# Gate/up weights in contiguous quarters, and three 64-slot blocks at the end of the routed expert stage

## The edit

The gate and up buffers become four contiguous quarters, each written by one transfer in which every partition takes one unbroken run of 8 x 352 elements; the product reads 352 contiguous columns. Hidden columns then stand in another order, and the one transpose of a group (L1688) becomes sixteen smaller ones that put the 32-column pieces into the partition quarters where the down product looks for them. The router finds the experts whose last block would hold 64 tokens or fewer, in order of their number; the last block of the first three of them is taken out of the loop and runs as one of three static blocks of two groups (64 slots) after it. These three blocks always run: where fewer than three such experts exist, a static block has no tokens but fetches weights and computes all the same. The rest of the blocks, now `nbig`, stay in the loop with three groups each. What is left out below are waits and counters rewritten to match, and the same unrolling on ScalarE.

```diff
--- before.py
+++ after.py
@@ -81,6 +81,8 @@
 GW, DW = FE // 4, D // 4
 CAP, NG, GS = 96, 3, 32
 NBLK = 14
+NLAST, NGL = 3, 2
+NGRP = NBLK * NG + NLAST * NGL
...
-        gbuf = place("gbuf", [P, NT, FE], F32, o_arena)
-        ubuf = place("ubuf", [P, NT, FE], F32, o_arena + NT * FE * 4)
+        gbuf = place("gbuf", [P, 4, NT, GW], F32, o_arena)
+        ubuf = place("ubuf", [P, 4, NT, GW], F32, o_arena + NT * FE * 4)
...
             def fetch_gate(ex):
 
                 for q in range(4):
-                    e.dma_start(gbuf[:, :, q * GW:(q + 1) * GW], moe[ex * MPER + 2 * q].rearrange(
-                        "p (k f) -> p k f", f=GW)).then_inc(g_landed, 16)
+                    e.dma_start(gbuf[:, q, :, :].rearrange("p k f -> p (k f)"), moe[ex * MPER + 2 * q]
+                                ).then_inc(g_landed, 16)
...
-            nblk = e.value_load(nbi[0:1, 0:1], min_val=NE, max_val=NBLK)
-            with e.Fori(1, nblk) as b:
+            nbig = e.value_load(nbi[0:1, 0:1], min_val=NE - NLAST, max_val=NBLK)
+            with e.Fori(1, nbig) as b:
                 ex = e.value_load(ebi[0:1, bass.ds(b, 1)], min_val=0, max_val=NE - 1)
                 e.wait_ge(m_done, b * 9 - 6)
                 fetch_gate(ex)
                 e.wait_ge(m_done, b * 9 - 3)
                 fetch_up(ex)
                 e.wait_ge(m_done, b * 9)
+                fetch_down(ex)
+            past = e.value_load(nbi[0:1, 1:2], min_val=NE - NLAST - 1, max_val=NBLK - 1)
+            for i in range(NLAST):
+                ex = e.value_load(ebi[0:1, NBLK + i:NBLK + i + 1], min_val=0, max_val=NE - 1)
+                free = (3, 6, 9) if i == 0 else (9 + 6 * i - 4, 9 + 6 * i - 2, 9 + 6 * i)
+                e.wait_ge(m_done, past * 9 + free[0])
+                fetch_gate(ex)
+                e.wait_ge(m_done, past * 9 + free[1])
+                fetch_up(ex)
+                e.wait_ge(m_done, past * 9 + free[2])
                 fetch_down(ex)
...
-            def pick(n):
+            def pick(n, groups):
 
                 e.wait_ge(now_ready, n + 1)
                 e.sem_inc(now_seen, 1)
-                for g in range(NG):
+                for g in range(groups):
                     e.indirect_dma_start(out=picked[:, g, :], out_offset=None, in_=rows_d[:, :],
                                          in_offset=bass.IndirectOffsetOnAxis(ap=now[:, g:g + 1], axis=0)
                                          ).then_inc(picked_landed, 16)
 
...
+            pick(0, NG)
...
+            nbig = e.value_load(nbi[0:1, 0:1], min_val=NE - NLAST, max_val=NBLK)
+            with e.Fori(0, nbig) as b:
+                pick(b + 1, NG)
+            for i in range(1, NLAST):
+                pick(nbig + i, NGL)
...
-            def scatter(n, h):
+            def scatter(n, h, groups):
 
                 e.wait_ge(acc_done, n * 8 + 4 * (h + 2))
-                for g in range(NG):
+                for g in range(groups):
                     for j in range(4):
                         mm = e.matmul(ps[4 + j][:, 0:T], y[32 * j:32 * j + 32, g, h * P:(h + 1) * P],
-                                      wt[32 * j:32 * j + 32, g, :], start=g == 0, stop=g == NG - 1)
-                        if g == NG - 1:
+                                      wt[32 * j:32 * j + 32, g, :], start=g == 0, stop=g == groups - 1)
+                        if g == groups - 1:
                             mm.then_inc(sc_done, 1)
...
-            def across(buf, k, j):
-                return buf[:, k, :].rearrange("p (f j c) -> p j f c", j=4, c=32)[:, j]
 
             def product(buf, g):
 
                 for k in range(NT):
                     for j in range(4):
-                        mm = e.matmul(ps[g][32 * j:32 * j + 32, 0:GW].rearrange("p (f c) -> p f c", c=32),
-                                      xg[:, g, k, :], across(buf, k, j), start=k == 0, stop=k == NT - 1)
+                        mm = e.matmul(ps[g][32 * j:32 * j + 32, 0:GW], xg[:, g, k, :], buf[:, j, k, :],
+                                      start=k == 0, stop=k == NT - 1)
                 mm.then_inc(m_done, 1)
 
-            def expert(b):
-                e.wait_ge(g_landed, b * 64 + 64)
-                for g in range(NG):
-                    e.wait_ge(y_ready, b * 3 + (g + 1))
-                    e.wait_ge(xs_ready, b * 3 + 3)
+            def expert(n, tokens, groups, done, before, ready):
...
+                e.wait_ge(g_landed, n * 64 + 64)
+                for g in range(groups):
+                    e.wait_ge(y_ready, before + (g + 1))
+                    e.wait_ge(xs_ready, tokens)
                     product(gbuf, g)
                     if g < 2:
                         if g == 0:
-                            e.wait_ge(y_ready, b * 3 + 3)
-                            e.wait_ge(wt_ready, b + 1)
-                        scatter(b, g)
-                e.wait_ge(u_landed, b * 64 + 64)
-                for g in range(NG):
-                    e.wait_ge(gsil_ready, b * 3 + (g + 1))
+                            e.wait_ge(y_ready, before + ready)
+                            e.wait_ge(wt_ready, n + 1)
+                        scatter(n, g, ready)
+                e.wait_ge(u_landed, n * 64 + 64)
+                for g in range(groups):
+                    e.wait_ge(gsil_ready, done + (g + 1))
                     product(ubuf, g)
-                e.wait_ge(d_landed, b * 64 + 64)
-                for g in range(NG):
-                    e.wait_ge(hT_ready, b * 3 + (g + 4))
+                e.wait_ge(d_landed, n * 64 + 64)
+                for g in range(groups):
+                    e.wait_ge(hT_ready, done + (g + 4))
                     for f in range(NFE):
                         for j in range(4):
...
-                expert(b)
-            expert(last)
-            nblk = last + 1
-            e.wait_ge(y_ready, nblk * 3 + 3)
-            e.wait_ge(wt_ready, nblk + 1)
-            scatter(nblk, 0)
-            scatter(nblk, 1)
-            e.wait_ge(acc_done, nblk * 8 + 16)
+            with e.Fori(0, nbig) as b:
+                expert(b, b * 3 + 3, NG, b * 3, b * 3, NG)
+            expert(nbig, nbig * 3 + 3, NGL, nbig * 3, nbig * 3, NG)
+            for i in range(1, NLAST):
+                expert(nbig + i, nbig * 3 + (3 + 2 * i), NGL, nbig * 3 + 2 * i, nbig * 3 + (1 + 2 * i), NGL)
+            end = nbig + NLAST
+            e.wait_ge(y_ready, nbig * 3 + (3 + 2 * NLAST))
+            e.wait_ge(wt_ready, end + 1)
+            scatter(end, 0, NGL)
+            scatter(end, 1, NGL)
+            e.wait_ge(acc_done, end * 8 + 16)
...
+            sq8 = lambda ap: ap.rearrange("p (e j) -> p e j", j=NE)
+            by_e = lambda ap: ap.unsqueeze(1).broadcast_to([P, NE, NE])
+            row8 = lambda ap: ap.unsqueeze(1).broadcast_to([P, 3, NE])
+            small_, nsm, fin, big, cut, move = (R(R_S + 8 * q, 8) for q in range(1, 7))
+            nbigf = R(R_S + 56, 1)
+            link(e.scalar_tensor_tensor(out=small_, in0=blocks, scalar=-float(CAP), in1=held, op0=ALU.mult, op1=ALU.add))
+            link(e.scalar_tensor_tensor(out=small_, in0=small_, scalar=float(NGL * GS - CAP), in1=R(R_S, 8), op0=ALU.is_le,
+                                        op1=ALU.mult))
+            link(e.tensor_tensor(sq8(R(R_A, 64)), by_e(small_), sq8(before), ALU.mult))
+            link(e.tensor_reduce(nsm, sq8(R(R_A, 64)), AX.X, ALU.add))
+            link(e.scalar_tensor_tensor(out=fin, in0=nsm, scalar=float(NLAST), in1=small_, op0=ALU.is_lt, op1=ALU.mult))
+            link(e.tensor_tensor(big, blocks, fin, ALU.subtract))
+            link(e.tensor_tensor(sq8(R(R_A, 64)), by_e(big), sq8(before), ALU.mult))
+            e.tensor_reduce(nbigf, big, AX.X, ALU.add)
+            e.tensor_scalar(cut, big, float(CAP), None, ALU.mult)
+            link(e.tensor_reduce(R(R_BASE, 8), sq8(R(R_A, 64)), AX.X, ALU.add))
+            e.tensor_tensor(move, R(R_BASE, 8), big, ALU.add)
             link(e.tensor_scalar(R(R_BASE, 8), R(R_BASE, 8), float(CAP), None, ALU.mult))
+            link(e.tensor_scalar(move, move, nbigf, -float(CAP), ALU.subtract, ALU.mult))
+            link(e.scalar_tensor_tensor(out=move, in0=nsm, scalar=float(NGL * GS), in1=move, op0=ALU.mult, op1=ALU.add))
+            link(e.tensor_tensor(move, move, fin, ALU.mult))
 
             slot = R(R_C, 24)
-            link(e.tensor_tensor(S3(slot), S3(R(R_N + 8, 24)), R(R_BASE, 8).unsqueeze(1).broadcast_to([P, 3, NE]),
-                                 ALU.add))
+            rank = S3(R(R_N + 8, 24))
+            e.tensor_tensor(S3(slot), rank, row8(R(R_BASE, 8)), ALU.add)
+            link(e.tensor_tensor(rank, rank, row8(cut), ALU.is_ge))
+            link(e.tensor_tensor(rank, rank, row8(move), ALU.mult))
+            link(e.tensor_tensor(S3(slot), S3(slot), rank, ALU.add))
             link(e.scalar_tensor_tensor(out=slot, in0=slot, scalar=1.0, in1=sel, op0=ALU.add, op1=ALU.mult))
             val = lambda n: R(R_V + 3 * n, 3)
```

(156 more changed lines are left out.)

## What the kernel has to compute

```python
logits = xt @ wr + br;  probs = softmax(logits)
topv, topi = lax.top_k(probs, 2);  topv = topv / sum(topv)
comb = jnp.sum(one_hot(topi, 8) * topv[..., None], axis=1)
for e in range(8):
    out = out + comb[:, e:e + 1] * ((silu(xt @ wg[e]) * (xt @ wu[e])) @ wd[e])
```

## The kernel as it stood

| | |
|---|---|
| median of three runs | 1434.41 us |
| span of the profiled execution | 1428.8 us |
| its own granted TensorE clock, mean | 0.967 |
| PE busy | 1331.4 us (93%) |
| DVE busy | 758.0 us (53%) |
| DMA moved | 332.45 MB, mean 233 GB/s |
| gate, up, down products (L888, L888, L912) | 135.8, 129.4, 129.9 us busy |
| groups gathered (L610) | 27 |
| gate transfers issued (L486) | 36 |

### Profiler output for the unedited kernel

One profiled execution on the slowest core, in us unless ns is written; L12 is line 12 of the kernel. 1 busy time (PEld: TensorE's weight loads), 2 busy tenths in 40 slices (PEclk: granted clock), 3 DMA queues, 4 the chain that ended last, 5 costly groups with the idle time before them and its releaser, 6 DMA issues.

```text
span 1428.8 us, 30075 instructions
## 1 busy us (share of the span) xinstructions
PE 1331.4 (93%) x12904; PEld 1042.0 (73%) x12904; DVE 758.0 (53%) x1543; ACT 427.6 (30%) x700; POOL 406.4 (28%) x193
## 2 busy tenths in 40 slices
PE   4999999998899999989999699977999999999995
PEld 2799898887799999988999688964544554455543
DVE  2499998394344444356999856752232213221223
ACT  3333474533333323243347344321000000010001
POOL 0299878400000000007998960001000000000000
PEclk9999999999999999999999989976999999999998
DMA  9775533435667764414443252782899999999951
GB/s 383 307 290 200 207 104 104 154 127 198 243 259 265 264 257 158 148 60 162 149 151 115 89 173 96 247 322 83 309 376 379 385 371 388 381 385 374 379 230 38
DMA packets 118823, 332.45 MB, mean 233 GB/s; under 512 B 6576, under 2 KB 81968, under 8 KB 110416
## 3 DMA queue, kind: packets, MB, share of 16 engines
q1 hardware_dynamic: 117440, 327.67, 62.4%
q0 software_dynamic: 1296, 3.54, 0.7%
HBM read 326.06 MB, written 5.13 MB: 232 GB/s over the span
## 4 chain that ended last, share of the span: by engine, by line
PE 68%; DVE 17%; POOL 5%; DMA 4%; ACT 2%; issue 2%; SPq 0%; DVEq 0%; ACTq 0%; POOLq 0%
PE ps L888 18%; PE ps L625 10%; PE ps L626 10%; PE ps L627 10%; PE ps L912 9%; DVE ps L1283 5%; POOL wlo L540 3%; PE ps L669 3%; PE ps L876 3%; DMA raw<-in_stream 2%; DMA ada<-in_ada 2%; PE ps L692 2%; DVE wlo L1211 2%; POOL prod L560 2%; PE ps L652 1%
## 5 line engine op out<-in xcount | busy, mean ns | idle before, releaser
L625 PE MATMUL ps<-xn_hi,whi 128*128 128x320 f32 x1168 | 371.4, 318 | 24.4 <-POOL wlo L540 15.0
L626 PE MATMUL ps<-xn_lo,whi 128*128 128x320 f32 x1168 | 363.4, 311 | 0.0
L627 PE MATMUL ps<-xn_hi,wlo 128*128 128x320 f32 x1168 | 363.4, 311 | 0.0
L540 POOL TENSOR_TENSOR wlo<-raw,whi 128x1024 fp32r<-128x1024 f32 x100 | 263.8, 2659 | 89.3 <-ACT whi L947 89.0
L947 ACT ACTIVATE whi<-raw 128x1024 fp32r<-128x1024 f32 x192 | 201.9, 1058 | 205.8 <-PE ps L627 115.3
L625 PEld LDWEIGHTS ps<-xn_hi,whi 128*128 128x128 f32 x1168 | 221.7, 190 | 36.1 <-POOL wlo L540 17.9
L626 PEld LDWEIGHTS ps<-xn_lo,whi 128*128 128x128 f32 x1168 | 221.8, 190 | 1.0
L627 PEld LDWEIGHTS ps<-xn_hi,wlo 128*128 128x128 f32 x1168 | 221.6, 190 | 0.0
L1211 DVE TENSOR_TENSOR wlo<-raw,whi 128x1024 fp32r<-128x1024 f32 x92 | 112.2, 1222 | 155.3 <-ACT whi L947 155.3
L1283 DVE SCALAR_TENSOR_TENSOR ps<-upad,cols,ps 128x256 f32<-128x256 f32 x464 | 185.9, 482 | 0.0
L1660 DVE TENSOR_TENSOR acc<-acc,ps 128x320 f32<-128x320 f32 x80 | 33.6, 482 | 218.6 <-PE ps L876 218.6
(11 more groups left out here) (254 smaller groups left out, 1689.9 us busy)
## 6 DMA issues: line engine op xcount, KB each, us to landing
raw<-in_stream SPq DMA_DIRECT2D x210, 512.0 KB, 3.9
gbuf<-in_moe SPq DMA_DIRECT2D x36, 1408.0 KB, 13.0
dbuf<-in_moe SPq DMA_DIRECT2D x36, 1408.0 KB, 14.6
ubuf<-in_moe SPq DMA_DIRECT2D x36, 1408.0 KB, 15.5
ada<-in_ada SPq DMA_DIRECT2D x24, 2048.0 KB, 8.3
out_cc<-packed SPq DMA_DIRECT2D x2, 1080.0 KB, 9.1
wrg<-in_wrg SPq DMA_DIRECT2D x2, 1024.0 KB, 21.0
cc_stage<-in_cc SPq DMA_DIRECT2D x2, 960.0 KB, 7.4
```

The source lines that it names most:

```text
L540: e.tensor_tensor(wlo[:, s, :], raw[:, s, :], whi[:, s, :].bitcast(F32), ALU.subtract).then_inc(lo_pool, 1)
L625: e.matmul(out, w[0], x2[0], start=start, stop=False)
L626: e.matmul(out, w[0], x2[1], start=False, stop=False)
L627: return e.matmul(out, w[1], x2[0], start=False, stop=stop)
```

## On the chip

Change in run time: -1.8%.

The kernel takes 1408.18 us (median of four runs, 1405.76 to 1408.93) against 1433.91 us before (median of four, 1432.31 to 1439.93), 25.7 us less. The ratio of the times is 0.9821, with a 95% interval of 0.9804 to 0.9838. It is faster by far more than the runs scatter, and some 5 us above the forecast of 1403, within its range of 1391 to 1418.

What follows compares the result with a forecast made beforehand. TensorE was taken to bound full blocks at 46.6 us and fetches the small ones; about 36 us saved there, less 4 us for the router, gave net 32 us less: 1403 us, range 1391 to 1418.

Steps and rivals of the forecast that it cites:

- full blocks would gain nothing from the faster fetches: Three-group blocks in the routed stage: faster fetches gain nothing, because TensorE still needs its 46.6 us.
- contiguous gate and up weights would arrive at the rate of the down weights: Weight fetches: contiguous gate and up transfers rise from about 367 GB/s to the down weights' about 425.
- the gain of the faster fetches in the static blocks alone: Two-group blocks: TensorE needs about 31 to 33 us, less than their weights take, so fetches take over there.
- the size of the static stretch: First small block's start to the last scatter: 107 us, where three blocks before took 140 and a scatter of 3.8.
- The fetch chain: From the first small block's start: seven fetches of 13.6 us run back to back, 95 us.
- The last down products: End of the last small block, after the seven fetches: the products take 9.6 us.
- The two last scatters: End of the routed stage, after the last down products: the scatter takes 2.5 us.
- The router's added VectorE steps: Router: some 18 dependent VectorE steps at about 0.2 us, 4 us more.
- The sixteen transposes of a group: VectorE, each group: about 3.5 us in place of 0.55, hidden behind 4.8 us of the next group's products.
- three experts would have a last block of 64 tokens or fewer: Routing: the saving needs three qualifying experts; two at 64 or fewer, beside the largest expert's remainder, were called likely.
- The price of only two: Only two experts qualify: an empty block runs, seven 46.6 us blocks precede the 107 us; about 1449 us, slower 0.16.

## Looking back

### Why the forecast held, and which terms were mis-sized

The main cause of the measured gain: the last three expert blocks shrink from three groups of slots to two, and TensorE's work in them with that, until the weight fetches become the limit, which the contiguous layout brings closer to TensorE's pace. Those three blocks, with the two scatters behind them, took 146.1 us before and 118.1 us after (129.0 us with the old layout), and the longer router takes 3.6 us back; the kernel went from 1433.91 to 1408.18 us. Below, these three blocks behind the loop are the static blocks, and the time from their start to the last scatter is the static stretch. With half of the gate and up weights left unfetched in these blocks alone, the kernel took 1391.61 us and the three blocks 102.5 us, with no wait on weights left: the fetches are what now bounds them.

- The forecast said that full blocks would gain nothing from the faster fetches, because TensorE sets their pace. Shown: 46.58 us per full block before and after, and with the contiguous layout alone the kernel took 1431.32 us beside 1431.64.
- It said that contiguous gate and up weights would arrive at the rate of the down weights, about 425 GB/s. Shown: 41.19 MB pass between 1271 and 1373 us, most 2.55 us slices between 410 and 433 GB/s, where pieces of 1408 bytes had run at 351 to 379. The Trainium skill, in "DMA: Bandwidth & Descriptors", section Bandwidth, gives 425 GB/s for a 16 MB load issued from GpSimd; the trace agrees with these loads of 1408 KB from SyncE, back to back, at about 422 over the first 38 slices. The Trainium skill, in "DMA: Bandwidth & Descriptors", section Specifications, names 512 bytes as the smallest transfer for line rate; here runs of 1408 bytes were still some 13% short of the long ones (367 against about 424), and the measurement decides.
- It put the gain of the faster fetches in the static blocks alone, so the two parts should need each other. Shown: the layout alone brings 0.3 us, within its interval of nothing, the small blocks alone 11.9 us, both together 25.7.
- The step that failed is the size of the static stretch: 107 us forecast, 118.1 measured. The fetch chain (the first static block's down weights and both others' weights) was taken to start with the first static block and to end with its last byte, seven fetches of 13.6 us, 95.2 in all. The last down weights were usable 101.6 us after that start, 6.4 later. The queue was not empty: it moved 41.19 MB in the stretch where seven fetches are 40.4, since the first static block's own up weights, asked for at 1257.48, were in part still on their way, which is about 2 us. The last two slices, at 292 and 31 GB/s, are some 3 us' worth of transfers missing: the stream has run out and the products have not begun. That leaves about 1.5 us for a rate a little under 425 and the token gathers.
- The last down products were put at 9.6 us and took 11.39, because TensorE's granted clock, 1.00 through the wait before them, fell to half some 0.4 us after they began and came back only near 1377 us. The two last scatters were put at 2.5 us and took 5.1 with the waits between them. The corresponding waits of before (0.67 and 1.75 us) were left out as well, so this term of about 2.5 us was missed on both sides and cancels, which is luck and not reasoning. In all 28.0 us came off where 36 was forecast.
- The router's added VectorE steps were put at 4 us and took 3.6. The sixteen transposes of a group were put at 3.5 us and took 4.38; they hid behind the products, as was said, but for 0.33 us in the first static block (and in each of the three once no wait on weights covers it, with half of those weights left unfetched).
- That three experts would have a last block of 64 tokens or fewer was shown by no row before; it was a bet, and it held: 25 gathers are six full blocks and three static blocks. The price of only two was put at 1449 us; with the router made to move only two for the same input, the kernel took 1455.44 (a single run), and its static stretch took 120.0 us, under-sized by the same 107. So the change's sign hangs on the routing: it wins 25.7 us for this input and, by that run, would lose about 24 for one with the same nine blocks and only two such experts.

### What to carry to other kernels

Where compute and transfers run nearly level (a block has 46.58 us of products beside 17.3 MB of weights, about 45 us at the 382 GB/s that the two full blocks from 1265 us moved before), cutting one of them gains only down to the other, and the cut that is worth nothing alone can double the gain of the other one. Find both limits per block before sizing a saving, and look where transfers have slack: after the change the queue still paused in the full blocks (four slices of 55 to 159 GB/s between 1080 and 1270 us) and never in the three small ones behind them. Small blocks placed between full ones might use those pauses for their fetches; no run tried it. An optimisation that depends on how tokens fall should be costed for the fall that defeats it, because a block that always runs pays for its weights even when it is empty.

### What was not expected of the hardware

TensorE's clock, by the granted clock in the windows of the kernel after (columns: window in us, its length, busy time of PE, PEld, DVE, ACT and POOL with counts, granted clock as a share of full speed, DMA share, GB/s):

```profile
1326.90:1330.70 3.80, 0.00 (x0) 0.00 (x0) 3.60 (x13) 0.00 (x0) 0.00 (x0) 0.76 1.00 421
1330.80:1333.30 2.50, 2.50 (x24) 1.16 (x28) 1.97 (x7) 0.00 (x0) 0.00 (x0) 0.50 1.02 428
1333.40:1335.90 2.50, 2.50 (x32) 1.21 (x28) 0.00 (x0) 0.00 (x0) 0.00 (x0) 0.54 1.03 426
1336.00:1338.50 2.50, 2.50 (x52) 1.45 (x48) 0.00 (x0) 0.29 (x1) 0.00 (x0) 1.00 1.00 424
...
1370.50:1372.80 2.30, 0.00 (x0) 0.00 (x0) 2.17 (x8) 0.00 (x0) 0.00 (x0) 1.00 0.08 34
...
1372.90:1375.00 2.10, 2.10 (x24) 1.21 (x28) 1.99 (x9) 0.00 (x0) 0.00 (x0) 0.59 0.00 0
```

In the wait of 3.95 us the clock fell after about 2 us, and it stood at half, the 1.2 GHz level, through about the first 5 us of the next products, and then returned to 2.4 GHz; those 176 products took 12.13 us where 9.92 was enough in the first static block. The wait's length did not settle it: a wait of 3.94 us with the small blocks alone was followed by 9.70 us, all at 1.00, and a wait of 2.45 us in the kernel after by 11.39. In that last case the clock was still at 1.00 for the whole wait and the first 0.2 us of the products and fell only then, with the products already running. In the whole change only this last loss, 11.39 - 9.70 or about 1.7 us, lies on the path, since earlier ones end in a wait for weights anyway. The Trainium skill, in "TensorE: Matmul & The Clock Gate", Part 1, names 1.2 GHz and 2.4 GHz as the two states of the gate, the lower one following idleness; these rows agree, as the clock fell in or just behind the waits.

A second point is VectorE: sixteen transposes of 32 partitions by 64 or 96 elements take 4.38 us where one of 128 by 352 took 0.546 before, eight times as long for the same elements.
